# Which sequences have their first key pages staged through DRAM in a fused hybrid-decoder step

## What was changed

The 32 staged pages are page 0 of each tile of sequences 0 to 3 instead of 1 to 4. Of them 24 instead of 16 come from the first part of the lists, so that the search loop, which stages one page after each of its last 20 half steps, stages 20 instead of 16. SyncE waits for the last stores and reads back the staged pages of tiles 0 to 2 of sequence 0 around the first near page, ahead of the bias table, and those of tiles 3 to 7 after the first rows of queries and values of the prompt. Sequence 4 has both pages gathered by GpSimd.

```diff
-STAGED = [(b, t, 0) for b in (1, 2, 3, 4) for t in range(8)]
-FROM_FIRST_LISTS = 16
+STAGED = [(b, t, 0) for b in (0, 1, 2, 3) for t in range(8)]
+FROM_FIRST_LISTS = 24
...
             sp.wait_ge(pj_ready, UPOS[("h", (3, 2))] + 1)
+            def staged_rows(b, t):
+                ...
+            for i in range(4):
+                sp.wait_ge(bounce_out[i], bounce_emptied(i, len(STAGED)))
+            staged_rows(0, 0)
             near_page(0, 1, ck, kring, near_in[0], k_used)
+            staged_rows(0, 1)
+            staged_rows(0, 2)
             sp.wait_ge(pj_ready, len(UNITS))
             sp.wait_ge(bt_out, 16)
             sp.dma_start(nbias, ...).then_inc(nbias_in, 16)
             ...
             sp.dma_start(V[0:SMP, NB, :], vs).then_inc(v_back[1], 16)
             block_back(1)
...
-            def staged_rows(b, t):
-                ...
+            for t in range(3, NPAGE_TILES):
+                staged_rows(0, t)
             for b in range(1, DB):
-                if (b, 0, 0) in STAGE_NO:
-                    for i in range(4):
-                        sp.wait_ge(bounce_out[i], bounce_emptied(i, len(STAGED)))
                 staged_rows(b, 0)
                 near_page(b, 9 * b + 1, ck, kring, near_in[0], k_used)
```

More of the change, by code:

```diff
@@ L833, in _ @@
             sp.wait_ge(pj_ready, UPOS[("h", (3, 2))] + 1)
+            def staged_rows(b, t):
+                r = k_order(b, t)
+                for kk in range(2):
+                    if (b, t, kk) in STAGE_NO:
+                        n = STAGE_NO[b, t, kk]
+                        sp.wait_ge(k_used, r + 1)
+                        sp.dma_start(kring[:, r % 4, kk, :], kscr[n * P:(n + 1) * P, :]).then_inc(kring_back[r % 4], 16)
+            for i in range(4):
+                sp.wait_ge(bounce_out[i], bounce_emptied(i, len(STAGED)))
+            staged_rows(0, 0)
             near_page(0, 1, ck, kring, near_in[0], k_used)
+            staged_rows(0, 1)
+            staged_rows(0, 2)
             sp.wait_ge(pj_ready, len(UNITS))
```

## The program it belongs to

```python
# 8 sampled sequences x 8 new tokens, a paged cache of 4096 positions each, pages of 128 rows
def sample_attention(q, k_new, v_new, qi, ki_new, wi, cache_k, cache_v, cache_kidx, page_table, rel_bias):
    ...
    idx = select_keys(indexer_scores(qi, wi, ki_all), q_pos, n_sel)      # 256 keys of each query
    in_past = idx < past
    phys = jax.vmap(lambda pt, i: pt[i])(page_table, pidx // PAGE_SIZE)  # where they lie in the cache
    off = pidx % PAGE_SIZE
    def gather(cache, new):
        return jnp.where(in_past[..., None, None], cache[phys, off], gather_rows(new, nidx))
    return sparse_attend(q, gather(cache_k, k_new), gather(cache_v, v_new), q_pos, idx, rel_bias)
```

## Baseline

| what | value |
|---|---|
| median of three runs | 1794.16 us |
| profiled execution, its own time | 1800.54 us |
| profiled execution, span | 1798.8 us |
| PE busy | 1680.2 us, 93% |
| PEld, DVE, ACT, POOL busy | 79%, 48%, 38%, 32% |
| mean granted TensorE clock | 0.965 of full speed |
| DMA read / written | 152.01 MB / 20.88 MB, mean 96 GB/s |

### Profiler output for the unedited kernel

How to read it: one execution, slowest core, us unless ns; L and a number is a source line. 1 busy time by engine, 2 the same in 40 slices (tenths; PEclk the granted TensorE clock), 3 DMA queues, 4 the chain that set the end, 5 groups by cost and what they waited for, 6 DMA issues and landing times.

```text
span 1798.8 us, 29654 instructions
## 1 busy us (share of the span) xinstructions
PE 1680.2 (93%) x11324; PEld 1425.9 (79%) x11324; DVE 857.9 (48%) x2059; ACT 687.8 (38%) x1448; POOL 582.0 (32%) x715
## 2 busy tenths in 40 slices
PE   8999999999888887777799999999999999999998
PEld 6653554999755555555569999999999999999997
DVE  5587889995533444435555442423232323232424
ACT  4565876784244443333351221212121212211223
POOL 1101335575545545545412422222222213040400
PEclk9999999999889988888999999999999999999999
DMA  8211320255766665544570102011111111111102
GB/s 243 48 47 51 117 73 30 69 176 164 250 204 218 216 182 156 152 140 141 161 220 1 47 1 78 17 47 47 47 47 47 47 47 47 47 47 47 59 1 100
DMA packets 88619, 174.34 MB, mean 97 GB/s; under 512 B 10619, under 2 KB 38639, under 8 KB 88258
## 3 DMA queue, kind: packets, MB, share of 16 engines
q1 hardware_dynamic: 67138, 101.17, 17.3%
q0 software_dynamic: 21376, 71.75, 13.3%
HBM read 152.01 MB, written 20.88 MB: 96 GB/s over the span
## 4 chain that ended last, share of the span: by engine, by line
PE 72%; issue 8%; DVE 7%; another core or an unknown queue 6%; ACT 4%; DMA 1%; DVEq 0%; SPq 0%; ACTq 0%; POOL 0%
PE psum L2044 7%; PE psum L2034 7%; PE psum L2046 7%; PE psum L2045 7%; PE psum L2033 7%; PE psum L2032 7%; PE psum L1849 2%; PE psum L1549 2%; PE psum L1550 2%; PE psum L1551 2%; PE psum L1506 2%; PE psum L1827 2%; PE psum L1973 2%; PE psum L1969 2%
## 5 line engine op out<-in xcount | busy, mean ns | idle before, releaser
L2032 PE MATMUL psum<-n_hi,wup_hi 128*128 128x384 f32 (+1 forms) x768 | 251.0, 327 | 0.0
L2044 PE MATMUL psum<-h_hi,wdn_hi 128*128 128x384 f32 (+1 forms) x768 | 250.9, 327 | 0.0
L2034 PE MATMUL psum<-n_hi,wup_lo 128*128 128x384 f32 (+1 forms) x768 | 250.8, 327 | 0.0
L2033 PE MATMUL psum<-n_lo,wup_hi 128*128 128x384 f32 (+1 forms) x768 | 250.8, 327 | 0.0
L2046 PE MATMUL psum<-h_hi,wdn_lo 128*128 128x384 f32 (+1 forms) x768 | 250.2, 326 | 0.0
L2045 PE MATMUL psum<-h_lo,wdn_hi 128*128 128x384 f32 (+1 forms) x768 | 250.1, 326 | 0.0
L2699 DVE TENSOR_TENSOR h_lo<-h_full,h_hi 128x384 fp32r<-128x384 f32 (+1 forms) x96 | 115.1, 1213 | 258.4 <-ACT h_hi L1381 249.5
L1373 ACT ACTIVATE hrelu<-psum 128x384 f32<-128x384 f32 (+1 forms) x96 | 45.4, 473 | 502.8 <-PE psum L2034 502.8
L2704 DVE TENSOR_TENSOR x_region<-psum,x_region 128x384 f32<-128x384 f32 (+1 forms) x192 | 102.9, 536 | 252.8 <-PE psum L2046 251.7
L1044 POOL TENSOR_TENSOR wup_lo<-wup_full,wup_hi 128x4096 fp32r<-128x4096 f32 x8 | 72.5, 9067 | 386.5 <-ACT wup_hi L1349 386.5
L1220 ACT ACTIVATE arena<-x_region,arena 128x384 bf16<-128x384 f32 (+2 forms) x192 | 166.5, 872 | 6.3 <-POOL arena L969 6.3
(11 more groups left out here) (349 smaller groups left out, 3300.7 us busy)
## 6 DMA issues: line engine op xcount, KB each, us to landing
wup_full<-in_w_up SPq DMA_DIRECT2D x8, 2048.0 KB, 7.7
wdn_full<-in_w_down SPq DMA_DIRECT2D x8, 2048.0 KB, 7.8
arena<-k_scratch SPq DMA_DIRECT2D x32, 256.0 KB
arena<-in_x_prompt SPq DMA_DIRECT2D x14, 512.0 KB, 10.0
arena<-in_w_in SPq DMA_DIRECT2D x3, 2048.0 KB
arena<-in_w_in SPq DMA_DIRECT2D x12, 512.0 KB
k_scratch<-arena SPq DMA_DIRECT2D x24, 256.0 KB
out<-arena SPq DMA_DIRECT2D x17, 256.0 KB, 8.8
```

Of the source, the lines that this page charges most:

```text
L2032: pe.matmul(b, wu_hi[:, k, col], n_hi[:, k, o:o + w], start=(k == 0), stop=False)
L2033: pe.matmul(b, wu_hi[:, k, col], n_lo[:, k, o:o + w], start=False, stop=False)
L2034: i = pe.matmul(b, wu_lo[:, k, col], n_hi[:, k, o:o + w], start=False, stop=(k == KT - 1))
L2044: pe.matmul(b, wd_hi[:, f, col], h_hi[:, hf, 0:w], start=(f == 0), stop=False)
```

## Expected

It took TensorE's waits for key tiles at the start of the attention stage as the time to win. The sum was 2.1 - 0.5 - 0.3 = 1.3 us saved, likeliest 1792.9 us, range 1786.5 to 1798.5 us.

## Timing with the edit

About level: a run takes 0.26% more time than it did.

The kernel after takes 1800.24 us (median of 19 runs, 1793.23 to 1807.91). The kernel before, run beside it as often, takes 1795.82 us (1789.18 to 1798.36). The ratio is 1.0026, 95% interval 1.0013 to 1.0039: about 4.7 us slower. The profiled execution took 1803.94 us, its span is 1802.2 us.

A forecast was written before the change was run, and what follows sets the result against it.

The forecast's parts named there:

- The start: Attention stage, tiles 0 to 2 of sequence 0: keys lie in SBUF when TensorE wants them, 2.1 us saved.
- The two waits that I had priced: TensorE idle ahead of tiles 1 and 2 of sequence 0: 1.2 of 1.85 us and all 0.92 us saved.
- the start of the stage would not move: Start of the attention stage: hangs on VectorE's last projection copies, so it does not move; no saving counted.
- The wait for tile 3 of sequence 0: Tile 3 of sequence 0: read-back stands behind SyncE's wait for the prompt's first value block, 0.5 us lost.
- Sequence 4: the step that failed: Stage of sequence 4, 32 gathers rather than 24: GpSimd, busy 24.98 of 50 us, absorbs them, about 0.3 us lost.
- The way to the other side that I named: Sequence 4's gathers queue behind value gathers, tile 3 lands late: 8 us lost against 2.1 saved; slower by over 0.2%: 0.22.
- its two terms: Tile 3 of sequence 0 landing 4 us late, and half a us lost for each of eight tiles of sequence 4.

## Afterwards

### Why the prediction was wrong

The change moves eight gathers from the tiles of sequence 0 to those of sequence 4. I forecast 1792.9 us, 1.3 us under the kernel before, with 1786.5 to 1798.5 us as the range; the kernel takes 1800.24 us, 1.0026 times (1.0013 to 1.0039) the kernel before.

**The main cause.** Eight added indirect gathers of GpSimd, issued among its others within sixteen short steps of the attention stage, make these steps 7 to 12 us longer, and the start of the stage gives back only about 5 us of it. The steps take 57.2 and 52.5 us in two executions of the kernel after, and 45.2 us before. With the eight pages read back by SyncE, and not gathered, they take 44.7 us; with sequence 4 gathered whole and sequence 0 as before, 52.6 us. TensorE's idle time without a visible wait in these steps is 6.4 to 11.5 us in the four traces with the added gathers, and 0.6 to 2.7 us in the four without. In whole times the kernel after took 1.0020 to 1.0053 times the kernel before on the chip where the one with the pages read back took 0.9960 to 1.0015 times. The kernel with sequence 4 gathered whole and sequence 0 as before does not show the loss in its whole time, 1.0012 times (0.9989 to 1.0036); a start about 2 us shorter explains only a part of that, and the rest is open.

**The start: right in direction, its term too small.** I counted 2.1 us for key tiles that lie ready when TensorE wants them. The trace shows 5.2 us at the first logits, and 6.4 us some steps on. The two waits that I had priced, ahead of tiles 1 and 2, went from 1.85 and 0.92 us to 0.78 us and none, as I had counted. I had also said that the start of the stage would not move, and it did: TensorE turned tile 0 at 467.35 us instead of 468.49 us, after 0.20 us of idle time instead of 1.52 us. The rest came together with a clock that I had left out, 0.91 instead of 0.66 of full speed over the 20 us from 466 us. How much the clock gave is open: with only one more wait ahead of each key tile of sequence 0 added to the kernel before, it was 0.83 over the same 20 us, and the first logits came hardly sooner. Counted from the end of the projections in each trace, they come after 12.2 to 12.9 us in the five traces of kernels that stage sequences 0 to 3, after 17.6 us in the kernel before and after 17.0 us with the added waits. A part of the gain belongs to the shorter staging: with 24 pages staged and sequence 0 gathered as before, they came after 15.1 us.

**The wait for tile 3 of sequence 0: it came, and was larger.** I took 0.5 us off, since its read-back would stand behind a wait of SyncE. That wait did end earlier, at 474.31 instead of 482.54 us, but the read-back landed only at 480.20 us, and TensorE stood idle for 1.33 us ahead of its turn at 480.29 us, where it had not been idle before. In a second execution it was 1.03 us.

**Sequence 4: the step that failed.** I said that GpSimd, busy 24.98 of 50 us around there, would absorb eight more gathers for 0.3 us. GpSimd did absorb them: in the trace every page landed 10 us or more before TensorE turned it. It was the others that paid, 7 to 12 us. I had looked only for a wait for data.

**The way to the other side that I named**, at 1800.1 us, came nearly to the measured time, but by luck: neither of its two terms was what happened. It had 4 us for a late tile 3, which cost 1.3 us, and half a us for each tile of sequence 4, in all 4 us where 7 to 12 us were lost, against a start that gave 5 us and not 2.1 us. I had the added gathers stand behind others in GpSimd's queue and land late. They did not land late, and with small additions in their place, GpSimd busy 31.00 of 42.2 us, the same steps took only 42.2 us. Nor are the bytes the cause: with 16 rows instead of 128 in each added gather the steps took 53.3 us and the kernel 1.0027 times the kernel before, where the kernel after on the same chip took 1.0037. That eight more waits shift TensorE's instructions is not it either: with these alone added to the kernel before the steps took 44.9 us. The clock does not divide the traces either: the steps took 52.5 us at 0.97 of full speed in the kernel after, and 45.2 us at 0.92 before.

**What stays open** is the link between the issue of a gather and the others. In one trace of the kernel after, TensorE's matmuls at the near page of sequence 4 come four at a time with gaps of 1.0 us, where none waits for a semaphore, while gathers go out back to back. But in a second execution these sixteen matmuls took 1.8 us instead of 4.8 us, they took 2.8 us in the kernel before with eight waits more and no gather more, and the kernel before has such gaps as well, at the near page of sequence 2. Runs of six gathers in later, longer steps (from 694.9 and 723.9 us) show no such gaps, so the number of gathers alone doesn't tell when it happens. That the added gathers make the steps longer is thus shown by taking them out and putting them in, and not by any single row. The Trainium skill, page "DMA: Bandwidth & Descriptors", section "SWDGE vs HWDGE vs iDMA", says that for GpSimd's DMAs the descriptors are written by GpSimd into rings in SBUF, and that those issued by hardware never touch this path. The runs agree so far that with the pages read back by SyncE the steps stay at 42.2 to 45.2 us, and with the same pages gathered they take 52.5 to 57.2 us; that the rings are what the engines collide on is shown by no run here.

### What to carry to other kernels

Price an indirect gather twice: by when its data land, and by what its issue does to the engines that run beside it. Where steps are short and gathers already go out almost back to back, moving eight more there cost 7 to 12 us, and taking them away from the place where the pipeline was still filling gave 5 us. The share of time in which an engine is busy says whether the issuing engine can take more work, and nothing of what the others will pay.

### What the runs showed of the hardware that I had not expected

- A gather of 16 rows of 2 KB mostly occupied GpSimd for 0.85 us, one of 128 rows for 0.95 us, and cost the kernel about the same.
- Sixteen small matmuls that wait for nothing took 1.2 us in one place, and 3.6 and 4.8 us in others while four gathers went out in a row; which places are slow changed from one execution to the next.
- A read-back of 256 KB that SyncE issued at 474.69 us, together with three more, landed only at 480.20 us.
